# The layout in HBM of a 1 MB weight unit: two blocks of 128 x 4 KB in place of one of 128 x 8 KB

## The chip, the cores and the metric

The kernel runs on all 8 NeuronCores of one Trainium2 chip, in one launch, without any exchange between the cores. The metric is the device time of the slowest core, in microseconds, median of the runs. All data is 32-bit float.

## The reference

One trunk layer over 256 tokens of width 2048: an input layer norm, a projection `h @ w_in` (width 6208), two token mixers on parts of it, then a product-key expert retrieval.

```python
z = h @ w_in                          # u_ssm 1024, c_q 512, c_kv 512, k_r 64, g_attn 2048, g_ssm 2048
q  = rms_norm(c_q) @ w_uq             # 16 heads of 128 + 64 (rope)
kv = rms_norm(c_kv) @ w_ukv           # 16 heads of 128 + 128
attn = chunk_causal_attention(q, k, v)
y = gelu(s5_ssm(u_ssm, ...)); ssm = y * sigmoid(y @ w_glu)
merged = sigmoid(g_attn) * (attn @ w_proj_attn) + sigmoid(g_ssm) * (ssm @ w_proj_ssm)
x1 = layer_norm(alpha * h + merged @ w_out)
# expert retrieval: 8 heads x top 16 of 16384 experts, for each token
s = (x1 @ w_peer_q) . sub_keys; expert, gate = top-k of the sums of two halves' top 16
ffn = sum_k gate_k * gelu(x1 . u_tab[expert_k]) * v_tab[expert_k]
out = layer_norm(alpha * x1 + ffn)
```

## The kernel before, in words

Each core owns 32 of the 256 tokens and computes them to the end; what it needs of the tokens before its own (the states of the scan, the keys and values) it computes itself. So each core reads all the weights, some 130 MB, and gathers the expert rows of its own tokens, 67 MB.

The weights come as a stream. `stream(w)` (L1335) cuts them on the host into 122 units of 1 MB, in the order in which TensorE will want them: `row_blocks` makes units of 128 rows (the partitions) by `SW` = 2048 floats, four blocks of 512 columns side by side. One more unit, `in_kr`, is a half of that, 128 rows of 1024 floats (4 KB each). The order is written out by hand in `PLAN`; `UNITS` is the list of 123 units that comes from it. In SBUF there is a ring of `RING` = 8 buffers of 1 MB (128 partitions x 8 KB). SP issues one DMA per unit (L341 for the first, L352 for the others, L350 for `in_kr`): from the ninth on it waits until TensorE has used the unit eight places before (`s_used`), then issues, and the landing raises `s_land` of that buffer by 16. TensorE walks through the same list (`STEPS`): for each unit it waits for its `s_land`, multiplies, and raises `s_used`.

Between units TensorE does the other steps of the plan: the transposes of the input, tables and carries of the scan, folds of partial sums, scores and so on. The scan itself (VectorE, L784) stands between 170 and 215 us. The stages in order are: input projection with the scan's preparation (to 165 us), scan and latents (to 215), rest of the scan's output, attention, value (to 281), attention projection and output projection (281 to 370), a norm over the row (to 381), the query projection of the experts with the top-k (381 to 425), and the expert rows. Those are gathered by GpSimd (L606, indirect DMAs of 128 rows of 8 KB, on the software queue) into the ring's buffers and six extra ones; VectorE makes the dot products (L988), TensorE the weighted sums (L1323).

The program's DMA queues: SP's (with most of the stream), ScalarE's (some constants and keys), GpSimd's (the gathers). In the profile SP's is q1, GpSimd's q0.

Of the kernel before, what the change touches and what calls it, by code (L numbers as in the profile page):

```python
# [32 lines left out]
P = 128  # L33
# [19 lines left out]
SW = 2048  # L53
# [9 lines left out]
RING = 8  # L63
# [77 lines left out]
def build(nc, a, out):  # L141
    with ExitStack() as ctx:
        def sem(name):
            return ctx.enter_context(nc.semaphore(name))

        def at(name, kib, shape, dt=F32, more=0):
            return nc.alloc_sbuf_tensor_at(name, shape, dt, offset=BASE + int(kib * 1024) + more)
# [5 lines left out]
        ring = [at(f"ring{i}", 8 * i, [P, SW]) for i in range(RING)]  # L153
# [13 lines left out]
        u = at("u", 128, [P, TT, SSM])  # L167
# [96 lines left out]
        s_land = [sem(f"unit_landed{i}") for i in range(RING)]  # L264
# [70 lines left out]
        @block.sync  # L335
        def _(sp):
            sp.dma_start(prm[:, 0:3, :], a["ssm_prm"]).then_inc(s_par, 16)
            for t in range(TT):
                sp.dma_start(x[:, t, :], a["x"][t]).then_inc(s_x[t], 16)
            sp.dma_start(early[:], a["early"]).then_inc(s_const, 16)  # L340
            sp.dma_start(ring[0][:], a["stream"][0]).then_inc(s_land[0], 16)  # L341
            sp.dma_start(bc_in[:], a["ssm_bc"]).then_inc(s_bc, 16)
            n = 0
            for u, (stage, b, p) in enumerate(UNITS):
                if u >= RING:
                    sp.wait_ge(s_used, u - RING + 1)
                if u == 0:
                    n += 1
                elif stage == "kr":
                    sp.dma_start(ring[u % RING][:, 0:KC * ROPE], a["kr"]).then_inc(s_land[u % RING], 16)  # L350
                else:
                    sp.dma_start(ring[u % RING][:], a["stream"][n]).then_inc(s_land[u % RING], 16)  # L352
                    n += 1
            sp.wait_ge(s_rows, 2)
            sp.dma_start(out, res[:]).then_inc(s_outd, 16)
            sp.wait_ge(s_outd, 16)
# [641 lines left out]
        def _(pe):  # L998
# [39 lines left out]
            for st in STEPS:  # L1038
                kind, *rest = st
                if kind == "unit":  # L1040
                    stage, b, p = rest
                    w = ring[u_count % RING]
                    if stage in ROWS:
                        n, (_, parts) = BLOCK[(stage, b)], ROWS[stage]
                        if p == 0 and n >= 2:
                            pe.wait_ge(s_part, n - 1)
# [282 lines left out]
def row_blocks(w):  # L1329

    k, n = w.shape
    return w.reshape(k // 512, 4, P, n // 512, 512).transpose(3, 0, 2, 1, 4).reshape(-1, P, SW)


def stream(w):  # L1335

    w_in, w_uq, w_ukv = w["w_in"][0], w["w_uq"][0], w["w_ukv"][0]
    o_q = SSM
    o_kv, o_kr = o_q + LAT, o_q + 2 * LAT
    o_ga = o_kr + ROPE  # L1340
    o_gs = o_ga + D
    uq = w_uq.reshape(LAT, HEADS, NOPE + ROPE)
    ukv = w_ukv.reshape(LAT, HEADS, 2 * NOPE)
    stages = {
        "ssm": row_blocks(w_in[:, :SSM]), "q_lat": row_blocks(w_in[:, o_q:o_kv]),
        "kv": row_blocks(w_in[:, o_kv:o_kr]), "gate_a": row_blocks(w_in[:, o_ga:o_gs]),
        "gate_s": row_blocks(w_in[:, o_gs:]), "q_rope": row_blocks(uq[:, :, NOPE:].reshape(LAT, -1)),
        "q_nope": row_blocks(uq[:, :, :NOPE].reshape(LAT, -1)),
        "q_abs": ukv[:, :, :NOPE].transpose(2, 1, 0).reshape(P, HG, SW).transpose(1, 0, 2),
        "value": row_blocks(ukv[:, :, NOPE:].reshape(LAT, -1)), "proj_a": row_blocks(w["w_proj_attn"][0]),  # L1350
        "glu": row_blocks(w["w_glu"][0]), "proj_s": row_blocks(w["w_proj_ssm"][0]), "out": row_blocks(w["w_out"][0]),
        "peer": row_blocks(w["w_peer_q"][0]),
    }
    units = []
    for stage, b, p in UNITS:
        if stage != "kr":
            per = ROWS[stage][1] if stage in ROWS else 4
            units.append(stages[stage][b * per + p])
    kr = w_in[:, o_kr:o_ga].reshape(KC, P, ROPE).transpose(1, 0, 2).reshape(P, KC * ROPE)
    return np.stack(units), kr  # L1360


def context(core):
# [76 lines left out]
```

## Time and profile before

| | us |
|---|---|
| median of 3 runs | 643.61 (642.55 to 656.4) |
| span of the profiled execution, slowest core (core 6) | 623.0 |
| spans of the 8 cores | 613.8 to 623.0 |
| TensorE busy in it | 420.6 (68%) |
| VectorE, GpSimd, ScalarE busy | 225.7, 210.4, 98.5 |
| DMA, mean over the span | 323 GB/s, 200.93 MB |

The span runs from the first to the last instruction of the core; the time of a run also holds what lies before and behind it. Times are microseconds from the span's start, each core on its own clock. The DMA share is the mean busy share of the core's 16 DMA engines; as it is made from the time that packets take, it can lie a little above 1 in a short stretch. A packet is one piece that one DMA engine moves; a DMA of 128 rows of 8 KB makes 128 of them and 16 small ones that raise the semaphore. Matmuls are pipelined, and their ends are modelled.

### The profile page before, as it was taken

The page shows a single profiled execution, that of the slowest core. Times are in us where ns is not written, and L with a number is a line of the kernel's source. Part 1 is how long each engine was busy: PE and PEld are TensorE (multiplying, and loading weights), DVE is VectorE, ACT ScalarE, POOL GpSimd, SP SyncE. Part 2 cuts the span into 40 slices and gives each one's busy share as a digit, 9 for nine tenths or more (in the row PEclk, how much of TensorE's full clock was granted, in tenths as well). Part 3 has the DMA queues.
Part 4 walks back from the last instruction along what each step waited for, and adds up shares of the span by engine and source line. Part 5 has one row for each costly group of instructions (what it writes and reads, how often), then busy time and mean ns, then how long its engine had stood idle before and what let it go on. Part 6 is the DMA issues. An engine that isn't in the chain of part 4 may idle for free.

```text
span 623.0 us, 6183 instructions; the slowest of 8 cores (613.8 to 623.0 us)
## 1 busy us (share of the span) xinstructions
PE 420.6 (68%) x2358; PEld 179.8 (29%) x2358; DVE 225.7 (36%) x577; ACT 98.5 (16%) x193; POOL 210.4 (34%) x240
## 2 busy tenths in 40 slices
PE   0899999989999797999776567674105404503654
PEld 0544444563554445474220002332000000000000
DVE  6830000432379702000000012668999173074002
ACT  3620302103102462222000003211000000000000
POOL 0299898500006710000000000032566385286310
PEclk9999999967999899999656666765555555555556
DMA  7999999999977799999999999999999999999993
GB/s 233 341 346 341 331 335 336 346 336 340 320 238 211 280 309 334 341 336 341 339 328 348 339 341 342 327 339 340 337 341 338 327 343 343 336 337 347 341 330 144
DMA packets 28175, 200.93 MB, mean 323 GB/s; under 512 B 3273, under 2 KB 3529, under 8 KB 3826
## 3 DMA queue, kind: packets, MB, share of 16 engines
q1 hardware_dynamic: 18576, 132.10, 63.3%
q0 software_dynamic: 9216, 67.11, 31.5%
q10 hardware_dynamic: 354, 1.32, 0.7%
q8 instruction: 19, 0.31, 0.2%
q14 instruction: 10, 0.08, 0.1%
HBM read 200.26 MB, written 0.26 MB: 322 GB/s over the span
## 4 chain that ended last, share of the span: by engine, by line
PE 34%; DMA 31%; DVE 12%; POOL 12%; issue 9%; SPq 1%; ACT 1%; POOLq 0%; DVEq 0%; ACTq 0%
DMA ring<-in_stream 25%; PE bank L1063 9%; PE bank L1074 8%; POOL ring L606 7%; POOL extra L606 4%; DVE junk L988 3%; PE bank L1114 3%; PE bank L1153 3%; DMA extra<-in_experts_v,idx 2%; PE bank L1084 2%; DMA ring<-in_experts_v,idx 2%; DVE z_own L784 2%; PE bank L1059 2%; PE bank L1222 1%; PE bank L1238 1%
## 5 line engine op out<-in xcount | busy, mean ns | idle before, releaser
L606 POOL DMA_INDIRECT extra<-in_experts_u,idx x18 | 26.5, 1473 | 210.7 <-DVEq L977 184.8
L1323 PE MATMUL bank<-ring,wd 128*32 128x512 f32 x160 | 37.6, 1031 | 47.3 <-DMA ring<-in_experts_v,idx 47.3
L1063 PE MATMUL bank<-ring,hT 128*32 128x512 f32 x416 | 61.5, 698 | 7.9 <-DMA ring<-in_stream 7.9
L1323 PE MATMUL bank<-extra,wd 128*32 128x512 f32 x96 | 23.2, 1060 | 64.2 <-DMA extra<-in_experts_v,idx 64.2
L1074 PE MATMUL bank<-ring,hT 128*128 128x512 f32 x128 | 56.1, 593 | 0.9 <-DMA ring<-in_stream 0.9
L988 DVE SCALAR_TENSOR_TENSOR junk<-ring,h_rep 128x2048 f32<-128x2048 f32 x14 | 32.1, 2292 | 41.2 <-DMA ring<-in_experts_u,idx 40.2
L406 ACT ACTIVATE part<-bank 128x512 f32<-128x512 f32 x41 | 24.4, 595 | 135.2 <-PE bank L1063 125.6
L988 DVE SCALAR_TENSOR_TENSOR junk<-extra,h_rep 128x2048 f32<-128x2048 f32 x18 | 41.3, 2295 | 8.2 <-DMA extra<-in_experts_u,idx 7.5
L606 POOL DMA_INDIRECT ring<-in_experts_v,idx x20 | 36.1, 1804 | 22.3 <-issue 20.4
L1114 PEld LDWEIGHTS bank<-early,part 128*128 128x128 f32 x240 | 34.2, 218 | 29.8 <-issue 26.1
L1114 PE MATMUL bank<-early,part 128*128 128x32 f32 x240 | 36.8, 301 | 4.8 <-ACT part L406 4.8
L1063 PE MATMUL bank<-ring,mixT 128*32 128x512 f32 x128 | 27.7, 932 | 16.6 <-DMA ring<-in_stream 15.8
L1074 PEld LDWEIGHTS bank<-ring,hT 128*128 128x128 f32 x128 | 23.8, 190 | 29.6 <-issue 29.6
L587 POOL TENSOR_TENSOR xs<-z_own,turns 128x512 f32<-128x512 f32 x4 | 5.1, 1272 | 76.4 <-DVE z_own L784 76.4
L868 DVE TENSOR_SCALAR u<-bank,early 128x512 f32<-128x512 f32 x4 | 2.8, 747 | 72.8 <-PE bank L1074 72.8
L1084 PE MATMUL bank<-ring,hT 128*128 128x512 f32 x64 | 28.4, 597 | 0.0
L1323 PEld LDWEIGHTS bank<-ring,wd 128*32 128x32 f32 x160 | 4.0, 139 | 81.7 <-DMA ring<-in_experts_v,idx 53.6
L606 POOL DMA_INDIRECT ring<-in_experts_u,idx x14 | 17.5, 1247 | 29.7 <-issue 26.7
L1323 PEld LDWEIGHTS bank<-extra,wd 128*32 128x32 f32 x96 | 2.5, 139 | 84.9 <-issue 31.3
L1063 PE MATMUL bank<-ring,attT 128*32 128x512 f32 x128 | 22.1, 788 | 7.2 <-DMA ring<-in_stream 7.2
L606 POOL DMA_INDIRECT extra<-in_experts_v,idx x12 | 19.8, 1648 | 19.2 <-issue 15.5
L727 DVE TENSOR_TENSOR ssm_m<-bank,bb_rows 128x512 f32<-128x512 f32 x16 | 10.3, 686 | 37.3 <-PE bank L1153 37.2
(278 smaller groups left out, 598.4 us busy)
## 6 DMA issues: line engine op xcount, KB each, us to landing
ring<-in_stream SPq DMA_DIRECT2D x122, 1024.0 KB, 17.7
x<-in_x SPq DMA_DIRECT2D x2, 1024.0 KB, 9.0
bc_in<-in_ssm_bc SPq DMA_DIRECT2D x1, 1024.0 KB, 15.3
keysT<-in_keysT ACTq DMA_DIRECT2D x1, 1024.0 KB, 13.5
ring<-in_kr SPq DMA_DIRECT2D x1, 512.0 KB, 5.4
ring<-in_experts_v,idx POOLq DMA_INDIRECT x20, 14.8
extra<-in_experts_u,idx POOLq DMA_INDIRECT x18, 14.7
out<-res SPq DMA_DIRECT2D x1, 256.0 KB, 2.1
```

What stands on the lines that cost most here:

```text
L406: act.activation(part[n % 2][:], acc[n % 2][:], ACT.Copy).then_inc(s_part, 1)
L606: pool.indirect_dma_start(out=slot(g)[:], out_offset=None, in_=a["experts_" + w], in_offset=at_).then_inc(s_gath[g % SLOTS], 16)
L727: last = dve.tensor_tensor(m[c], v, b, ALU.mult)
L784: last = dve.tensor_tensor_scan(z_own[:, s, ri, :], r, m0[:, k, ri, :], begin[:, ri, s:s + 1], ALU.mult, ALU.add)
L988: dve.scalar_tensor_tensor(junk[:], slot(g)[:], 1.0, h_rep[:], ALU.mult, ALU.mult, accum_out=dot[:, b, i // 4, i % 4:i % 4 + 1]).then_inc( ...
L1059: last = pe.matmul(o[:, v], olT[:, j, TO * (4 * b + h):TO * (4 * b + h + 1)], w[:, 512 * j + P * h:512 * j + P * (h + 1)], start=True, sto ...
L1063: last = pe.matmul(o, k, w[:, 512 * j:512 * (j + 1)], start=p == 0, stop=p == parts - 1)
L1074: last = pe.matmul(o[t][:], hT[:, 4 * p + j, t * P:(t + 1) * P], w[:, 512 * j:512 * (j + 1)], start=p == 0 and j == 0, stop=p == 3 and j == 3)
L1084: last = pe.matmul(kvb[t][:], hT[:, 4 * p + j, t * P:(t + 1) * P], w[:, 512 * j:512 * (j + 1)], start=p == 0 and j == 0, stop=p == 3 and j ...
L1114: last = pe.matmul(o[:, TO * c:TO * (c + 1)], part[n % 2][:, c * P:(c + 1) * P], fours[:, 0:TO], start=True, stop=True)
L1153: last = pe.matmul(o[:, 64 * n:64 * (n + 1)].rearrange("p (a h) -> p a h", a=TT), powers[:, s, n % 2, :], u[:, :, 32 * s:32 * (s + 1)], st ...
L1323: last = pe.matmul(acc[0][TO * c:TO * (c + 1), :], wd[b % 2][:, i, :], slot(g)[:, 512 * c:512 * (c + 1)], start=False, stop=n == PAIRS * P ...
```

## The change

`stream` returns the same bytes in another order: the array of 122 units, 128 rows of 2048 floats each, is cut at the middle of each row and turned to (122, 2, 128, 1024). Each unit is still one contiguous 1 MB in HBM, but now it holds the left halves of all 128 rows and behind them the right halves. The DMA's source is rearranged to partition, half, column; its destination, the same 8 KB of each partition as before, is written as two halves of 1024 floats. The number of DMAs, their order, semaphores and the data in SBUF stay the same. `in_kr` is not touched.

```diff
-            sp.dma_start(ring[0][:], a["stream"][0]).then_inc(s_land[0], 16)
+            def halves_of(n):
+                return a["stream"][n].rearrange("a p c -> p a c")
+
+            sp.dma_start(ring[0][:].rearrange("p (a c) -> p a c", a=2), halves_of(0)).then_inc(s_land[0], 16)
...
-                    sp.dma_start(ring[u % RING][:], a["stream"][n]).then_inc(s_land[u % RING], 16)
+                    sp.dma_start(ring[u % RING][:].rearrange("p (a c) -> p a c", a=2),
+                                 halves_of(n)).then_inc(s_land[u % RING], 16)
...
-    return np.stack(units), kr
+    return np.stack(units).reshape(-1, P, 2, SW // 2).transpose(0, 2, 1, 3), kr
```

## Rows read from the trace of the kernel before

**Rows 1.** The page: the span in 40 slices, and the DMA queues.

```profile
DMA  7999999999977799999999999999999999999993
GB/s 233 341 346 341 331 335 336 346 336 340 320 238 211 280 309 334 341 336 341 339 328 348 339 341 342 327 339 340 337 341 338 327 343 343 336 337 347 341 330 144
DMA packets 28175, 200.93 MB, mean 323 GB/s; under 512 B 3273, under 2 KB 3529, under 8 KB 3826
...
q1 hardware_dynamic: 18576, 132.10, 63.3%
```

**Rows 2.** The page: chain that ended last, by engine.

```profile
PE 34%; DMA 31%; DVE 12%; POOL 12%; issue 9%; SPq 1%; ACT 1%; POOLq 0%; DVEq 0%; ACTq 0%
```

**Rows 3.** Busy time by stretch, core 6.

```profile
core 6: us, PE busy (x) PEld busy (x) DVE busy (x) ACT busy (x) POOL busy (x), PEclk, DMA share, GB/s
...
35.00:112.00 77.00, 76.37 (x346) 35.91 (x346) 4.09 (x8) 14.39 (x27) 70.73 (x117) 1.00 1.00 336
112.00:129.00 17.00, 13.77 (x117) 7.67 (x120) 6.95 (x11) 2.84 (x6) 5.79 (x11) 0.99 1.01 344
...
165.00:215.00 50.00, 46.34 (x357) 23.66 (x356) 41.70 (x131) 10.49 (x21) 19.75 (x19) 0.97 0.81 261
215.00:281.00 66.00, 60.96 (x456) 36.29 (x456) 6.10 (x14) 23.98 (x47) 4.68 (x4) 0.97 0.97 320
281.00:370.00 89.00, 64.46 (x350) 17.93 (x347) 4.38 (x11) 7.72 (x14) 0.00 (x0) 0.68 1.00 338
```

**Rows 4.** Chain of waits in three stretches: start us, us, what.

```profile
7.55 27.92 DMA ring<-in_stream
...
111.69 16.95 DMA ring<-in_stream
...
by line: DMA ring<-in_stream 91.8%; PE bank L1063 6.8%; ACT part L406 0.7%; PE bank L1059 0.5%; issue 0.4%
```

**Rows 5.** SP's DMA issues, and one line's issues to landing.

```profile
2.60 1.43 SPq L341 DMA_DIRECT2D ring<-in_stream  x1
...
4.85 5.45 SPq L352 DMA_DIRECT2D ring<-in_stream  x7
...
L352 SPq DMA_DIRECT2D ring<-in_stream x121: 327/328/1522, 4.8 to 394.3; - x121
...
DMA to landing us min/median/max: 6.1/17.8/32.8
...
383.65 10.97 SPq L352 DMA_DIRECT2D ring<-in_stream  x8
```

**Rows 6.** DMA queues within 281 to 370 us, then 425 to 580 us.

```profile
q1 hardware_dynamic: 4119, 30.00, 99.1%
...
q0 software_dynamic: 7201, 52.46, 99.5%
```

**Rows 7.** Busy time by stretch, 171 to 177 us, core 1 and core 0.

```profile
171.00:177.00 6.00, 6.00 (x30) 3.77 (x27) 5.62 (x31) 0.60 (x1) 0.00 (x0) 1.00 1.02 412
...
171.00:177.00 6.00, 6.00 (x52) 3.48 (x51) 3.72 (x13) 0.87 (x2) 0.00 (x0) 1.00 0.78 222
```

**Rows 8.** 281 to 370 us, core 0.

```profile
281.00:370.00 89.00, 63.36 (x343) 16.23 (x342) 5.36 (x13) 7.12 (x13) 0.00 (x0) 0.67 1.00 340
```

**Rows 9.** Stretch of in_kr, and the next: cores 6, 0, 1.

```profile
178.10:180.00 1.90, 1.90 (x16) 1.69 (x16) 1.73 (x15) 0.34 (x1) 0.00 (x0) 1.00 1.13 289
180.00:183.90 3.90, 3.90 (x11) 1.72 (x10) 3.73 (x16) 0.00 (x0) 0.00 (x0) 1.00 0.94 273
...
176.40:178.50 2.10, 2.10 (x18) 1.86 (x18) 1.92 (x15) 0.51 (x1) 0.00 (x0) 1.00 1.16 267
178.50:182.10 3.60, 3.60 (x10) 1.69 (x9) 3.43 (x14) 0.00 (x0) 0.00 (x0) 1.00 0.92 291
...
173.60:174.80 1.20, 1.20 (x4) 0.57 (x3) 1.10 (x7) 0.00 (x0) 0.00 (x0) 1.00 1.00 413
174.80:177.60 2.80, 2.80 (x8) 1.15 (x7) 2.73 (x10) 0.00 (x0) 0.00 (x0) 1.00 1.08 398
```

## The prediction

> **What bounds the kernel now.** I read four views, from coarse to fine. First the page: the DMA engines are at nine tenths or more in all but a few of the 40 slices, at 327 to 347 GB/s, and 132.10 of the 200.93 MB go over the queue that the change touches [rows 1]. DMA is only 31% of the chain that ended last [rows 2], so the second question is in which stages a landing sets the time. The third view, the busy time by stage [rows 3], gives a DMA share of 1.00 and 1.01 from 35 to 129 us and 1.00 from 281 to 370 us; from 165 to 215 us it is 0.81 (VectorE's scans hold TensorE up and the ring is full), from 215 to 281 us 0.97. With the slices of 15.6 us [rows 1] this makes one run of transfers back to back from the second slice to about 165 us, and another from about 215 us to the end.
>
> Fourth, the chain by stretch [rows 4] shows where the path touches that back-to-back stream. There are four places. (A) The first matmuls wait for landings until 35 us, and at 111.7 us a run of 16.95 us on landings begins that ends at 128.65 us; since DMA has not paused since the start, this landing is as late as all the bytes before it make it. (B) From 281 to 370 us the chain is 91.8% stream landings, and DMA has been without a real gap since about 220 us. (C) After the norm (TensorE idle around 370 to 381 us) eight units are issued between 383.65 and 394.6 us [rows 5]; they share the engines with the first gathers, and their landing takes up to 32.8 us. (D) From 425 us on only gathers of expert rows move, 52.46 MB by 580 us [rows 6]. The change does not touch these.
>
> How much a rate is worth follows. If the stream runs x% slower, A moves the path by 1% of about 120 us per per cent (8 to 128.65 us), B by 1% of about 147 us (220 to 367), C by 1% of about 30 us: together 3.0 us per per cent. Faster is worth less: in 35 to 112 us TensorE is busy 76.37 of 77 us and in 112 to 129 us 13.77 of 17 [rows 3], so A can give back at most 0.6 + 3.2 = 3.8 us; B and C give 1.8 us per per cent, as TensorE has cover there (64.5 of 89 us busy).
>
> **The change, part by part.** (1) *The issues.* 122 DMA instructions stay 122. With the rows in two pieces each should carry 256 pieces where it carried 128. Issuing one takes 328 ns; at the start, where the queue is filled, seven take 5.45 us and the first unit 1.43 us [rows 5]. If each took twice as long, 0.66 us per MB still lies under the 3.1 us that a unit of 1.049 MB takes at 339 GB/s. At the start the 2 MB of x ahead in the queue hide it: x is 6.2 us of transfer, and unit 0 is issued 2.6 us into the span. Cost 0, up to 1.4 us (another first issue) if that cover is gone; I take 0.
>
> (2) *The packets.* The queue's packets of 8 KB become twice as many of 4 KB: 122 x 128 = 15,616 more, on 18,576. What does one cost now? From 281 to 370 us the queue used 99.1% of 16 x 89 us = 1,411 us for 30.00 MB, that is 3,662 rows of 8 KB, 385 ns each. From 425 to 580 us the gathers used 0.995 x 16 x 155 = 2,468 us for 52.46 MB, 6,404 rows, again 385 ns [rows 6]. The gathers fetch 8 KB rows from places scattered over a table, the stream goes through one block after another, and one runs at 338 GB/s, the other at 339. The order of the addresses makes no difference at this grain. And 385 ns is not the engines' own pace: in 6 us in which core 1 ran 412 GB/s at a share of 1.02, a row took 16 x 8192 / 412 = 318 ns, while core 0 in its same stretch moved only 222 GB/s at a share of 0.78 [rows 7]. Later core 0 streams at 340 too, with a share of 1.00 [rows 8]. So a row spends some 67 ns (385 - 318) waiting for a memory that the cores share. A small fixed cost per packet would then be taken out of that wait and not be added.
>
> Does the trace have rows of 4 KB? One transfer: in_kr, 0.5 MB, 128 rows of 4 KB. Three cores, the stretch in which it lands and the one behind it with 8 KB rows [rows 9]: 289 against 273 GB/s (core 6), 267 against 291 (core 0), 413 against 398 (core 1). The ratios are 1.06, 0.92 and 1.04, their mean 1.01; the stretches are only 1.2 to 3.9 us long. I take 0.92 and 1.06 as the bounds. Core 1 shows that 4 KB rows can run at 413 GB/s, so the engines themselves are no bound at 339. In time: 8% slower is 8 x 3.0 = +24 us, 6% faster is 3.8 + 6 x 1.8 = -14.6 us. Of these I take the value nearest to the long stretches of [rows 6] and to the mean of the three, about no change, with a lean to the slow side for the doubled packets: 0.3%, +1 us.
>
> [...]
>
> (3) *Where the pieces lie.* Formerly the 16 engines worked in one block; now each piece pair lies 512 KB apart. The destination, and so every TensorE operand, is the same; units, semaphores and ring are the same. PE, DVE, ACT and POOL work: no change. Sum: 623.0 + 0 + 1 + 0 = 624 us span. Outside the span lie 643.6 - 623.0 = 20.6 us, which nothing here changes, so 644.6 us, against a median of 643.61.
>
> **The rivals.** *Packet cost is felt, within 2%.* If up to about half of core 0's loss of 8% came through, 1.5% to 4.3% slower, it is +4.5 to +12.9 us, 648 to 656.5. For it: core 0's 267 against 291. Against: the 67 ns of wait per row.
>
> *Slower by over 2%: the shared memory serves pieces of 4 KB less well.* Place: stages A, B and C, price 3.0 us per per cent; it decides from 4.3% (12.9 us), that is when the stream of 281 to 370 us falls from 338 to below 324 GB/s. At core 0's 8% it gives 644 + 24 = 668 us. For it: while kr lands, cores 6 and 0 have a share over 1 at only 289 and 267 GB/s [rows 9]. Against it: the stretches behind, with 8 KB rows, are as slow.
>
> *Faster: shorter pieces interleave better between cores.* The wait of 67 ns per row shrinks and the rate rises. At +1.5 to 5% it is 3.8 + 1.8 x (1.5 to 5) = 6.5 to 12.8 us less; over 2% needs more than 5%, 355 GB/s or more. For it: the 413 GB/s; against it: that a scattered fetch and a linear one are alike. [...]
>
> *The change does nothing:* the two pieces might be joined again at one side, so that packets stay 8 KB. Their addresses in HBM are 512 KB apart, so the read cannot be; the write could. Time: 644.
>
> **How the numbers follow.** A measurement of this kernel can tell about 2% (12.9 us) from no change. Within 1.5% in rate or not split: 0.48. Packet cost felt, 1.5 to 4.3%: 0.15. Interleaves better, 1.5 to 5%: 0.14. Slower by over 4.3%: 0.13. Faster by over 5%: 0.10. So same 0.48 + 0.15 + 0.14 = 0.77, slower 0.13, faster 0.10. The likeliest time is 644.6 us. The range takes the three middle cases and a little of both ends: 630.5 (a gain of 6%, 14 us) to 659 (a loss of about 4.8%).
>
> **What would show it.** Right: the queue has about 34,200 packets, packets under 8 KB rise from 3,826 to about 35,000; 281 to 370 us still at 335 to 342 GB/s with a share of 1.00; issue at 328 ns or at most twice that; the gathers at 339 GB/s as before. Wrong: a stream rate beyond 324 or 355 GB/s in that stage; a packet count that did not rise; a DMA share under 0.95 in 35 to 129 us, which would mean that issuing, not transfer, had become the limit; or gathers that changed their pace although nothing of theirs was edited.

## The result, and the profile after

The changed kernel takes 646.68 us (median of 7, 645.92 to 659.58) against 643.61 us for the one before (median of 7): ratio 1.0056, 95% interval 1.003 to 1.0082. It is about 3.6 us slower by the ratio, clear of noise, and "same" by the 2% bound. The page of the changed kernel, core 7 (the slices are of 16.1 us):

```profile
span 644.2 us, 6183 instructions; the slowest of 8 cores (625.8 to 644.2 us)
DMA  8999994999958889999999999999999999999993
GB/s 237 326 332 317 318 335 171 313 342 337 309 191 272 259 261 319 345 330 329 339 324 328 337 337 321 340 341 320 340 329 324 342 338 337 345 330 336 343 327 154
DMA packets 43791, 200.93 MB, mean 312 GB/s; under 512 B 3273, under 2 KB 3529, under 8 KB 35058
q1 hardware_dynamic: 34192, 132.10, 62.5%
```

The data packets of the units doubled as the diff says: 34,192 on SP's queue against 18,576 [rows 1] is 122 x 128 more, with the same 132.10 MB. The stretches that answer to [rows 3], the queue that answers to [rows 6], and the issues that answer to [rows 5]; first core 7, then core 4 in the same execution:

```profile
35.00:112.00 77.00, 76.00 (x276) 34.20 (x276) 3.28 (x6) 11.84 (x21) 70.73 (x117) 0.81 0.88 293
281.00:370.00 89.00, 69.04 (x463) 28.89 (x462) 3.98 (x11) 10.87 (x21) 0.00 (x0) 0.75 1.00 333
425.00:580.00 155.00, 48.42 (x224) 12.35 (x220) 96.67 (x204) 5.23 (x16) 81.95 (x49) 0.54 0.99 335
...
q1 hardware_dynamic: 7650, 29.49, 99.6%
...
L355 SPq DMA_DIRECT2D ring<-in_stream x121: 367/368/4863, 5.0 to 414.6; - x121
DMA to landing us min/median/max: 5.6/16.9/40.7
...
35.00:112.00 77.00, 76.25 (x343) 35.77 (x343) 2.49 (x4) 13.43 (x26) 70.72 (x118) 1.00 1.00 333
281.00:370.00 89.00, 65.39 (x346) 17.19 (x346) 4.38 (x11) 7.44 (x14) 0.00 (x0) 0.64 1.00 332
```

Three things are to be seen. The stream runs at 332 and 333 GB/s from 281 to 370 us where it ran at 338 [rows 3] and 340 [rows 8], with the share at 1.00 as before. From the packet row, 8 KB take 0.996 x 16 x 89 us / (29.49 MB / 8192) = 394 ns, 9 ns more than the 385 of the prediction. And core 7 is not core 4: from 35 to 112 us its TensorE has a mean granted clock of 0.81, is busy 76.00 of 77 us, and the DMA share is only 0.88. Core 4 has 1.00 and 1.00, and ends at 625.8 us.

In the traced execution of the kernel before, all cores had a mean granted clock of 0.746 to 0.769 over their span and ended by 623.0 us. In the 17 executions of that kernel timed beside the first experiments, the slowest core mostly had about 0.72 and a span near 640 us, and the time less the slowest span is 1.75 to 1.86 us in all 17, not 20.6.

Ratios with an interval leave out the executions in which one die runs longer at a lower clock; for the four kernels with quarters in a part of the units only two of before's 11 executions are left, so they stand as medians of all their runs, without an interval (by those two and their like the differences would be +1.5, -2.4, +9.3 and +6.8 us in the order of the table below).

### The profile page after: what moved, and what is told of

Read it like the earlier page. It is cut to its first block, busy times and chain, and to the rows that moved or that the text cites. A ratio compares the mean times of both kernels' runs of the same rounds, so it can differ in the third digit from the quotient of the medians.

```text
span 644.2 us, 6183 instructions; the slowest of 8 cores (625.8 to 644.2 us)
## 1 busy us (share of the span) xinstructions
PE 436.3 (68%) x2358; PEld 185.1 (29%) x2358; DVE 225.6 (35%) x577; ACT 99.0 (15%) x193; POOL 212.7 (33%) x240
## 3 DMA queue, kind: packets, MB, share of 16 engines
q1 hardware_dynamic: 34192, 132.10, 62.5%
## 4 chain that ended last, share of the span: by engine, by line
PE 38%; DMA 30%; DVE 14%; POOL 9%; issue 7%; SPq 2%; ACT 1%; DVEq 0%; POOLq 0%; ACTq 0%
DMA ring<-in_stream 25%; PE bank L1067 10%; PE bank L1078 9%; DVE junk L992 6%; POOL ring L610 5%; POOL extra L610 4%; PE bank L1118 3%; PE bank L1088 3%; PE bank L1157 3%; DMA extra<-in_experts_v,idx 2%; DMA ring<-in_experts_v,idx 2%; DVE z_own L788 2%; PE bank L1063 1%; PE bank L1142 1%; PE bank L1226 1%
## 5 line engine op out<-in xcount | busy, mean ns | idle before, releaser
L610 POOL DMA_INDIRECT extra<-in_experts_u,idx x18 | 30.2, 1677 | 213.5 <-DVEq L981 186.6
L1067 PE MATMUL bank<-ring,hT 128*32 128x512 f32 x416 | 64.5, 731 | 20.0 <-DMA ring<-in_stream 20.0
L1078 PE MATMUL bank<-ring,hT 128*128 128x512 f32 x128 | 67.6, 693 | 1.0 <-DMA ring<-in_stream 1.0
L1118 PEld LDWEIGHTS bank<-early,part 128*128 128x128 f32 x240 | 35.8, 227 | 29.2 <-issue 26.7
L1118 PE MATMUL bank<-early,part 128*128 128x32 f32 x240 | 38.5, 309 | 1.7 <-ACT part L410 1.7
L1078 PEld LDWEIGHTS bank<-ring,hT 128*128 128x128 f32 x128 | 27.6, 220 | 36.6 <-issue 36.6
L1088 PE MATMUL bank<-ring,hT 128*128 128x512 f32 x64 | 34.7, 705 | 0.0
L1067 PE MATMUL bank<-ring,attT 128*32 128x512 f32 x128 | 20.9, 750 | 8.7 <-DMA ring<-in_stream 8.7
L1067 PEld LDWEIGHTS bank<-ring,hT 128*32 128x32 f32 x416 | 11.9, 121 | 48.4 <-issue 27.0
```

Source lines behind the costliest of these rows:

```text
L610: pool.indirect_dma_start(out=slot(g)[:], out_offset=None, in_=a["experts_" + w], in_offset=at_).then_inc(s_gath[g % SLOTS], 16)
L1067: last = pe.matmul(o, k, w[:, 512 * j:512 * (j + 1)], start=p == 0, stop=p == parts - 1)
L1078: last = pe.matmul(o[t][:], hT[:, 4 * p + j, t * P:(t + 1) * P], w[:, 512 * j:512 * (j + 1)], start=p == 0 and j == 0, stop=p == 3 and j == 3)
L1088: last = pe.matmul(kvb[t][:], hT[:, 4 * p + j, t * P:(t + 1) * P], w[:, 512 * j:512 * (j + 1)], start=p == 0 and j == 0, stop=p == 3 and j ...
L1118: last = pe.matmul(o[:, TO * c:TO * (c + 1)], part[n % 2][:, c * P:(c + 1) * P], fours[:, 0:TO], start=True, stop=True)
```

## The experiments

Eleven kernels ran. The edits are on the reordering in `stream` and the DMA that reads it; the last two also make the ring one tensor and change what SP and TensorE wait for.

**More packets.** Quarters and eighths replace the halves:

```diff
-            sp.dma_start(ring[0][:].rearrange("p (a c) -> p a c", a=2), ...
+            sp.dma_start(ring[0][:].rearrange("p (a c) -> p a c", a=4), ...   # eighths: 8
-    return np.stack(units).reshape(-1, P, 2, SW // 2).transpose(0, 2, 1, 3), kr
+    return np.stack(units).reshape(-1, P, 4, SW // 4).transpose(0, 2, 1, 3), kr
```

> Each 1 MB unit as four blocks of 128 rows of 2 KB, where the change has two of 4 KB. Theory (each packet has a fixed cost that is not absorbed): in the changed kernel a row of 8 KB took 16 x 89 x 0.995 / (29.46 MB / 8192) = 394 ns against 385 before, 9 ns for one more packet. Three more packets then cost 27 ns, 412 ns, a stream rate of about 315 to 318 GB/s from 281 to 370 us on a core without other hindrance, and a time 1.5 to 2.5% over that of before. Rival (the shared memory is the limit and absorbs packet costs; the change's loss comes from where the pieces lie): rate 330 to 334 GB/s as in the changed kernel, time +0.3 to +0.9%.

> Eight blocks of 128 rows of 1 KB for each unit. Theory (fixed cost of 9 ns a packet, added): 385 + 7 x 9 = 448 ns for 8 KB, 290 GB/s, 33% of 3 us per per cent over a loss of 14%: 35 to 45 us more than before, 5.5 to 7%. Rival (absorbed by the wait for the memory up to the 67 ns that a row waits): 63 ns would just be absorbed, rate at or over 325 GB/s, time under +1%.

Measured: 669.43 us, ratio 1.0414 (1.0374 to 1.0453), and 701.62 us, ratio 1.0898 (1.0861 to 1.0936), beside 642.25 for before. SP's queue from 281 to 370 us, quarters, then eighths:

```profile
q1 hardware_dynamic: 14198, 28.19, 99.6%
...
q1 hardware_dynamic: 25498, 25.71, 97.8%
```

The same sum as above gives 412 and 444 ns for 8 KB. With 385 for one packet and 394 for two, this is 9, 27 and 59 ns for 1, 3 and 7 more packets: 8 to 9 ns each, not absorbed by any wait. It is not a matter of the core chosen: the means over the eight cores of each trace are 385.6, 393.8, 412.6 and 444.0 ns, and the cores of one trace lie within 3 ns of their mean for one and two packets, and within 7 ns for four and eight. The rival fell. But the times missed upward: 27 and 59 us more, where 1.5 to 2.5% and 5.5 to 7% stood. Something else costs as well.

**Place without count, count without place.**

```diff
# near: rows of 4 KB, the two of a row of 8 KB 256 B apart
+                return a["stream"][n][:, :, 0:SW // 2]
+    return np.pad(np.stack(units).reshape(-1, P, 2, SW // 2), ((0, 0), (0, 0), (0, 0), (0, 64))), kr
# apart: rows of 8 KB, 12 KB apart
+            sp.dma_start(ring[0][:], a["stream"][0][:, 0:SW])...
+    return np.pad(np.stack(units), ((0, 0), (0, 0), (0, 1024))), kr
```

> Rows of 4 KB again, but the two pieces of a row of 8 KB lie next to each other in HBM with 256 B of unused bytes between them, not 512 KB apart. Theory (the number of packets costs): as the changed kernel, 331 to 335 GB/s and +0.3 to +0.9%. Rival (the place of the pieces costs): back to 338 to 341 GB/s and within 0.2% of before.

> Rows of 8 KB as before, but with 4 KB of unused bytes behind each row in HBM, so that a unit is no longer one contiguous block and its rows lie 12 KB apart. Theory (only the number of packets counts): 338 to 341 GB/s and within 0.2% of before. Rival (contiguity and the place of the rows matter): below 335 GB/s and 0.5% or more slower.

Measured: near 647.60 us, ratio 1.0073 (1.0049 to 1.0097); apart 642.79, ratio 1.0008 (0.9993 to 1.0023). SP's queue from 281 to 370 us, near, then apart, and the stretches of apart:

```profile
q1 hardware_dynamic: 7648, 29.46, 98.8%
...
q1 hardware_dynamic: 4082, 29.72, 98.6%
...
35.00:112.00 77.00, 76.88 (x280) 34.39 (x280) 2.53 (x4) 12.41 (x22) 70.72 (x117) 0.81 0.88 294
281.00:370.00 89.00, 71.72 (x478) 30.03 (x476) 3.98 (x11) 11.86 (x22) 0.00 (x0) 0.77 0.99 335
```

That is 391 and 387 ns (means over the eight cores 392.0 and 384.9). The loss goes with the number of packets and not with their place, at the three places tried (512 KB apart, 256 B apart, rows 12 KB apart). Apart is also an execution of a kernel as fast as the one before in its usual form: clock 0.81 and DMA share 0.88 from 35 to 112 us.

**Where the packets cost.** Quarters only for a part of the units, the rest with 8 KB rows:

```diff
+def pieces(u):
+    return 4 if u <= 35 else 1      # 36 <= u <= 53; 54 <= u <= 106; u >= 115
...
+                    src = src.rearrange("(a p c) -> p a c", a=k, p=P)
+                    dst = dst.rearrange("p (a c) -> p a c", a=k)
```

> Only units 0 to 35 (the input projection and the scan's preparation, to about 129 us) come as four blocks of 2 KB rows, the rest as before. Theory (on the cores that set the time TensorE runs at a granted clock of 0.80 to 0.81 from 35 to 129 us and is the limit there, the DMA share is 0.87 to 0.92, so a slower stream is covered): at most +1.5 us, 0.25%. Rival (the prediction's stage A: 1.2 us per per cent of rate): 6.8% x 1.2 = +8 us, 1.3%.

> Only units 36 to 53 come in quarters (transfers of about 130 to 215 us, where TensorE and VectorE's scans hold the path and the units lie ready 10 us and more). Both theories: no change, within 0.3%. A slowdown of more would mean that quarters cost something besides transfer time, such as an engine's accesses to SBUF.

> Only units 54 to 106 come in quarters (215 to 370 us, stage B). Theory: DMA-bound, 1.47 us per per cent, rate loss 6.8% (412 against 385 ns for 8 KB): +10 us, 1.5%; the stretch of 281 to 370 us at 315 to 318 GB/s. Rival (B is not the place, most of the 26 us of all quarters comes from the last units): under +5 us.

> Only the last eight units, 115 to 122 (query projection of the experts, issued from about 384 us in the traced kernel before), come in quarters. Theory (when the gathers' queue and the stream's are both busy the DMA engines take about one packet of each in turn; a gather's packet has 8 KB, so 2 KB pieces give the stream a fifth of the bytes where 8 KB pieces give it half): the last units land 15 us or more later than before, the gathers run out of indices and the DMA engines idle: +8 to +16 us, 1.2 to 2.5%, with a hole in the DMA share between 450 and 490 us, and about as many packets on q1 as on q0 in the stretch where both run. Rival (only the rate counts): 6.8% x 0.3 = +2 us, 0.3%, no hole.

| units in quarters | us, median | beside before at 642.27 (641.43 to 643.12) |
|---|---|---|
| 0 to 35 | 644.04 (641.97 to 645.44) | +1.8 |
| 36 to 53 | 640.82 (640.11 to 641.72) | -1.5 |
| 54 to 106 | 652.06 (650.45 to 664.68) | +9.8 |
| 115 to 122 | 650.02 (644.14 to 651.98) | +7.8 |

The first units cost 1.8 us and not 8. Their stretch of 35 to 112 us, and then the stretch of 281 to 370 us of units 54 to 106:

```profile
35.00:112.00 77.00, 74.97 (x260) 33.99 (x256) 3.23 (x6) 11.59 (x21) 70.73 (x117) 0.80 0.91 286
...
281.00:370.00 89.00, 68.37 (x446) 28.34 (x442) 3.30 (x10) 10.60 (x20) 0.00 (x0) 0.69 0.99 319
```

In the first the share rises to 0.91 and not to 1.00: TensorE at 0.80, busy 74.97 of 77 us, sets the pace and covers the slower stream. The changed kernel's trace shows both cases side by side. On core 7, at 0.81, no landing stands in the chain of waits from 104 to 131 us. On core 4, at full clock, one does:

```profile
112.01 18.85 DMA ring<-in_stream
```

It ends at 130.86 us, where on core 4 before it ends at 128.97; over the four cores at full clock it ends 1.8 us later than on the same cores before. So the first units do cost time on cores at full clock, but those are not the cores that end last.

In the second kernel the rate is 319 GB/s and the time is +9.8 us where 10 was expected. The middle units cost nothing; that they seem 0.2% faster is unexplained and below what I would rest on.

The last eight units cost nearly as much as 53 of the attention. The two queues while both carry data, each with count, MB and share: before, core 6, 410 to 420 us; changed, core 7, 428 to 451; quarters for the last units, core 1, 426 to 455:

```profile
q0 software_dynamic: 235, 1.79, 49.7%
q1 hardware_dynamic: 222, 1.61, 47.1%
...
q0 software_dynamic: 749, 5.51, 73.1%
q1 hardware_dynamic: 552, 2.10, 26.8%
...
q0 software_dynamic: 1066, 7.82, 79.0%
q1 hardware_dynamic: 922, 1.82, 20.9%
```

The counts stay within 1.4 to 1 of each other while the megabytes go from 1.1 to 1, over 2.6 to 1, to 4.3 to 1. Whoever cuts its transfer finer got less of the engines in these stretches: the stream's share goes from 47.1% at 8 KB to 26.8% at 4 KB and 20.9% at 2 KB. The counts agree with engines that take about a packet of each queue in turn, which is an estimate from them; no view shows the order in which packets are served. The last unit then lands late, which holds up the last top-k, its indices, and the gathers. The run on the last landings in the chain of waits before (core 6) and in this kernel (core 1), then a gather's wait, and the two stretches around it:

```profile
394.29 30.20 DMA ring<-in_stream
...
415.98 43.81 DMA ring<-in_stream
...
478.28 2.70 POOL L622 DMA_INDIRECT extra<-in_experts_u,idx  x1 [13.34 <-DVE junk L1004]
...
470.00:480.00 10.00, 2.89 (x12) 1.12 (x12) 9.58 (x27) 1.59 (x3) 1.72 (x1) 0.50 0.51 179
480.00:485.00 5.00, 0.00 (x0) 0.00 (x0) 4.77 (x6) 0.00 (x0) 4.46 (x3) 0.50 0.68 213
```

The run is 43.81 us long instead of 30.20, the gathers then wait 13.34 us for VectorE to free a buffer, and the DMA share falls to 0.51 and 0.68: 4.9 + 1.6 = 6.5 us of the engines' time are lost, most of the 7.8. The other cores bear it out: cores 1, 2 and 6, with 7 to 8 us idle between 440 and 580 us, end at 644.3 to 647.4 us, the others, with 3 us at most, at 636.7 to 643.1. The rival (rate only, +2 us) fell, though the low end of its 6 runs, 644.14, is at 1.9 us.

The parts with quarters add up to 1.8 - 1.5 + 9.8 + 7.8 = 17.9 us, all together to 27. Units 107 to 114, in none of the parts, would add 8 x 3.1 x 6.8% = 1.7 us by their transfer time (an estimate), which leaves some 7 us. The trace of the kernel with all quarters shows where: the same hole, only larger. Its page (core 5, slices of 16.7 us) and its run on the last landings:

```profile
DMA  8999996999998999999999999999827999999993
GB/s 239 313 320 322 289 308 203 290 329 317 316 292 244 270 291 320 285 330 303 324 320 311 332 316 308 329 325 346 312 75 259 332 331 344 346 344 333 327 402 142
...
432.68 49.32 DMA ring<-in_stream
```

From 480 to 510 us the share is 0.59, 0.01 and 0.55 in three stretches of 10 us, so 18.5 us are lost, 12 more than with quarters for the last units only. Cores 1, 2 and 4, which lose at most 1.4 us between 440 and 580 us, end 13 to 19 us before core 5. The parts do not simply add: quarters everywhere make the last landing later still. What makes it so was not tried; in this kernel SP's issues took 2.5 us in the median and up to 8.4 us, against 0.33 and 1.5 in [rows 5].

**The change without its last units.**

```diff
+def pieces(u):
+    return 2 if u < 115 else 1
```

> The change as it was made (two blocks of 4 KB rows) for units 0 to 114; the last eight units keep rows of 8 KB. Theory (most of the change's 3.6 us is the packets' own time in stage B, and the last units' share is small at 4 KB): 2.3% x 1.5 = 3.4 us, between +0.3% and +0.7%, like the changed kernel less 0 to 1.5 us. Rival (the change's loss is mostly the last units, which get one third instead of one half of the bytes beside the gathers): within 0.2% of before.

Measured: 646.17 us beside 642.63, ratio 1.0067 (1.0042 to 1.0092). At 4 KB the share lost beside the gathers costs nothing that can be seen, and the changed kernel has no hole (DMA share 0.99 from 425 to 580 us). So the change's loss is the packets' own time. That most of it arises in the attention and output stage is worked out and not run by itself: 2.3% at the 1.44 us per per cent that quarters cost there gives 3.3 us of the 3.6. The rival fell.

**Larger packets.**

```diff
+def first_of_pair(u):
+    return u % 2 == 0 and 54 <= u <= 104      # or 2 <= u <= 48 or 54 <= u <= 120
...
+                    sp.wait_ge(s_used, u - RING + (2 if first_of_pair(u) else 1))
...
+                    src = a["stream"][n:n + 2].rearrange("a m -> (a m)").rearrange("(p c) -> p c", p=P)
+                    sp.dma_start(ring2[u % RING // 2][:], src).then_inc(s_land[u % RING], 16)
```

> The other direction: units 54 to 105 come in pairs, one DMA of 128 rows of 16 KB into two neighbouring buffers of the ring (one tensor over the whole ring, with the buffers as its slices). Theory (8 KB took 446, 412, 394 and 385 ns in packets of 1, 2, 4 and 8 KB, thus 9 ns a packet): 380.5 ns per 8 KB, 1.2% faster, 343 to 345 GB/s from 281 to 370 us if packets of 16 KB are made at all; -1.7 us, against up to 1 us given back because a unit can only be used when its pair has landed: 0 to -0.3%. Rival (HWDGE cuts at 8 KB or less, or the memory is the limit from 8 KB on): 338 to 341 GB/s, 0 to +0.5%.

> Pairs of 16 KB rows for units 2 to 49 and 54 to 121. Theory (packets taken in turn between the two queues): besides the 1.7 us of the attention stage the last units come sooner beside the gathers, as a packet of 16 KB stands against one of 8 KB; but the first units of each pair wait for their partner, and at the start, where each landing is waited for until 35 us, that costs up to 3 us: -0.5% to +0.5%. Rival (later issues, because SP waits for two used buffers, and landings in steps of 6.2 us cost more than packets give): over +0.5%.

Measured: 649.08 us, ratio 1.010 (1.0072 to 1.0127), and 654.02 us, ratio 1.0184 (1.0158 to 1.0211). In order: the first kernel's queue over the whole span and two of its stretches (core 1), the same two stretches of apart (core 4), and the first kernel's queue from 281 to 370 us (core 1):

```profile
q1 hardware_dynamic: 14832, 132.10, 60.0%
...
165.00:215.00 50.00, 50.00 (x221) 27.24 (x220) 27.83 (x86) 5.17 (x10) 8.30 (x8) 0.86 0.66 231
215.00:281.00 66.00, 53.81 (x432) 27.31 (x430) 21.61 (x59) 24.36 (x48) 16.09 (x14) 0.84 0.82 273
...
165.00:215.00 50.00, 50.00 (x222) 27.30 (x220) 28.88 (x92) 5.17 (x10) 8.31 (x8) 0.86 0.80 243
215.00:281.00 66.00, 57.71 (x482) 29.52 (x481) 21.19 (x55) 26.13 (x51) 16.15 (x14) 0.90 0.97 306
...
q1 hardware_dynamic: 2003, 29.30, 96.2%
```

Packets of 16 KB were made: 14,832 in all is 18,576 less 26 x (128 + 16) = 3,744. From 281 to 370 us 8 KB took 383 ns, on core 4 392 (29.52 MB at 99.1%), and 386.3 in the mean of the eight cores, against 385.6 before: the 4 ns that the count promised are not there. What is there is a DMA share of 0.66 and 0.82 where apart has 0.80 and 0.97. The edit makes each issue wait for two used buffers and each landing cover two units; which of these leaves the engines idle the runs do not separate. These coarser transfers lose more in waits than their packets could give. No version beat the kernel before by more than the unexplained 0.2% of the middle units.

## Why the prediction was right and where it was not

The change of less than 2%, its direction and the range held: 644.6 was forecast, 646.68 came. Several steps below them did not, and that the number came so near is in part luck.

- *What lies outside the span.* "623.0 + 20.6" failed. The outside is 1.8 us; the rest of the 20.6 was the difference between a quick traced execution and the usual ones. The sum came near the result since that whole difference was carried along unchanged.
- *A small fixed cost per packet "would then be taken out of that wait".* This step failed, and with it the likeliest case (rate within 1.5%). The runs show 385, 394, 412 and 444 ns for 8 KB in one, two, four and eight packets. A row's waiting absorbed nothing. (That wait was 61 ns and not 67: the 385 is reckoned with the queue's share of the time; with its share of 1.02 the row of [rows 7] took 324 ns and not 318. That another core's traffic is what a row waits for was read from [rows 7]. In the trace of e1_quarters cores 4 and 5 both move 344 GB/s from 470 to 480 us; from 490 to 500 us core 5 moves 5 and core 4, at a share of 1.00, 415. Whether a shared memory is what they wait for no run shows.) The rival "packet cost is felt, within 2%", given 0.15, is the one that happened in rate, with 2.1 to 2.3%; but its time, 648 us at least, was not reached. The three short stretches with in_kr, at 0.92 to 1.06, were too short to show 2%.
- *3.0 us per per cent of rate.* B was sized rightly: 6.8% of rate on units 54 to 106 cost 9.8 us, 1.44 us per per cent. A was mis-sized: 1.2 us per per cent was forecast, 1.8 us for 6.8% came, 0.3 per per cent. The step took TensorE at full clock from the traced execution; at 0.81 it covers the stream. For cores at full clock it was near: their landing came 1.8 us later for some 2%.
- The two errors worked against each other. 2.3% at the forecast's 3.0 us per per cent would have been 6.9 us; with A at 0.3, and B and C at 1.8, it is 4.8 us; measured 3.6, forecast 1.
- *What a faster stream gives.* The sum put in all 3.8 us of A at every gain. That is A's upper bound; at 1.5% A could give only 1.8 us, and the low end would be 4.5 us and not 6.5. Nothing here got faster, so no run turns on it.
- *C, 0.3 us per per cent.* For halves no run speaks against it: leaving the last units out brought no gain. For quarters it is off by several times: beside the gathers the stream had 20.9% of the engines, and a hole came behind it.
- The issues were put at nothing, and nearly are: 368 ns in place of 328. The first filling of the queue went beyond "twice as long": seven issues take 17.5 us where they took 5.45. Transfers run on behind it, and the wait for the first landings ends at 36.12 us (core 7) where it ended at 35.47 (core 6 before).
- *The signs.* The packet counts came as written, the rate of 281 to 370 us fell out of its 335 to 342 GB/s, and on core 7 the DMA share from 35 to 112 us is 0.88. By the prediction a share under 0.95 there would mean that issuing had become the limit. It does not: apart, with the issues of before, has 0.88 too, with TensorE at a clock of 0.81 and busy 76.88 of 77 us.
- The slower and faster rivals beyond 2% fell: the stream stayed between 324 and 355 GB/s. The place of the rows costs nothing, as apart shows (0.9993 to 1.0023).

## What to carry to other kernels

Count packets, not only bytes: with the DMA engines saturated (share 1.00) a packet cost some 9 ns over its bytes here, so 8 KB rows beat 4 KB ones by 2% of transfer time, and where the rows lay made no difference (near 391 ns, apart 387, beside 394 and 385). Before a stage's share is priced, compare the traced execution's span and clock with the timed ones; a stage that is transfer-bound on cores at full clock (core 4: clock 1.00, DMA share 1.00) may be TensorE-bound on those that set the time (core 7: 0.81, 0.88). And where two queues run side by side, the one whose transfer sets the path should not be the finer cut of the two: at 8, 4 and 2 KB against 8 KB it had 47.1, 26.8 and 20.9% of the engines here.

## What the runs showed that was not expected

Beside the gathers SP's queue had about as many packets as theirs, 922 against 1,066, so at 2 KB against 8 KB the stream got 1.82 of 9.64 MB. The fixed cost of about 9 ns stays although a row already takes some 60 ns more (385 against 324) than at the best rate of the prediction's rows. And packets of 16 KB exist, with no gain over 8 KB that these runs can tell. A late last unit also leaves the DMA engines without work: it opens a hole in the gathers, 6.5 us with quarters in the last units and 18.5 us with quarters in all.
